# First loads in quarters, the norm vector as a partition scale, 1 MB weight transfers, constants loaded later

### What is the reference?

```python
def _rmsnorm(x, g):
    return x * lax.rsqrt(jnp.mean(x * x, axis=-1, keepdims=True) + EPS) * g

def _swiglu_ffn(h, w_in, w_out):          # w_in 1024 x 5632, w_out 2816 x 1024
    gate, up = jnp.split(h @ w_in, 2, axis=-1)
    return (jax.nn.silu(gate) * up) @ w_out

for i in range(2):
    x = x + 0.5 * _swiglu_ffn(_rmsnorm(x, ffn_norm[i, 0]), ffn_w_in[i, 0], ffn_w_out[i, 0])
    h = _rmsnorm(x, mix_norm[i])
    x = x + (_conformer_conv(h, ...) if i == 0 else _diff_attention(h, ...))
    x = x + 0.5 * _swiglu_ffn(_rmsnorm(x, ffn_norm[i, 1]), ffn_w_in[i, 1], ffn_w_out[i, 1])
```

### Which lines change?

x comes by four quarters of 256 KB, and units 0 and 1 by quarters of 256 KB, interleaved with it; all later units come by one transfer of 1 MB each, from an input in which the host has laid the units out row by row. x is turned as it lands, without the norm vector; that is now a 128 x 8 table that comes with the identity and is applied as a scale per partition where ScalarE and VectorE split the turned tile, one 128 x 128 tile at a time. The split of units 0 and 1 goes by quarters, between the tiles. TensorE runs seven products on a constant before the first turn and four behind it. The squares of x come behind unit 2. The loads of the distances, the second norm vector, the convolution's table and its output bias wait for unit 7 to be rounded.

```diff
-        consts = sb("consts", [P, P + 2 * P])
-        ident = consts[:, 0:P]
-        dist = consts[:, P:3 * P]
+        first = sb("first", [P, P + KT])
+        ident = first[:, 0:P]
+        gain0 = first[:, P:P + KT]
+        dist = sb("dist", [P, 2 * P])[:, :]
...
+        def first_turn(block, k):
+            if block == 0:
+                return (pt[:, 0, 0:P], pt[:, 1, 0:P], acc[:, 1, 0:P], acc[:, 3, 0:P])[k]
+            cols = slice(k % 2 * P, (k % 2 + 1) * P)
+            return (pg[:, k // 2, cols], pt[:, k // 2, cols], acc[:, 1 + k // 2 * 2, cols])[block - 1]
...
-            def slot_free(n, i):
+            def load(n):
                 if n >= RAW:
-                    sp.wait_ge(lo_done, 2 * (n - RAW + 1) + i * 2 * RING)
...
+                    sp.wait_ge(lo_done, 2 * (n - RAW + 1))
+                sp.dma_start(raw[n % RAW][:, :], units[n]).then_inc(raw_ready[n % RAW], 16)
+            def load_quarter(n, k):
+                cols = slice(k * BANK, (k + 1) * BANK)
+                sp.dma_start(raw[n][:, cols], units[n][:, cols]).then_inc(quarter_ready[n][k], 16)
+            def load_x(half, t):
+                cols = slice(half * BANK, (half + 1) * BANK)
+                sp.dma_start(xs[:, t, cols], x[0, t * P:(t + 1) * P, cols]).then_inc(x_loaded[half][t], 16)
+            load_x(0, 0)
+            load_quarter(0, 0)
+            load_quarter(0, 1)
+            load_x(0, 1)
+            load_quarter(0, 2)
+            load_quarter(0, 3)
+            load_x(1, 0)
+            load_x(1, 1)
+            for k in range(4):
+                load_quarter(1, k)
+            for n in range(PIECED, UNITS):
+                load(n)
...
-            pool.wait_ge(x_loaded[TT - 1], 16)
-            load_gain(1)
-            pool.dma_start(table, conv_table).then_inc(table_loaded, 16)
-            pool.dma_start(b_out, conv_b_out[0].partition_broadcast(P)).then_inc(b_out_loaded, 16)
...
+                if kind == "turn" and a == 0:
+                    pool.wait_ge(hi_done, 2 * 8)
+                    load_gain(1)
+                    pool.dma_start(dist[:, :], shape_dist).then_inc(dist_loaded, 16)
+                    pool.dma_start(table, conv_table).then_inc(table_loaded, 16)
+                    pool.dma_start(b_out, conv_b_out[0].partition_broadcast(P)).then_inc(b_out_loaded, 16)
                 if kind == "turn" and a < 4:
-                    pool.wait_ge(xg_ready, 4 * (a + 1))
+                    if a:
+                        pool.wait_ge(xg_ready, 4 * a)
                     load_gain(a + 2)
...
+                early = norm == 0
+                if n >= 4:
                     unit_ready(n, i)
-                else:
-                    pe.wait_ge(lo_done, 1)
                 hi, lo = w_hi[n % RING], w_lo[n % RING]
                 pieces = [(k, t) for k in range(4) for t in range(TT)]
-                if norm is not None:
+                if early:
+                    pieces.sort(key=lambda piece: (piece[0] // 2, piece[1]))
+                elif norm is not None:
                     pieces.sort(key=lambda piece: piece[1])
                 for j, (k, t) in enumerate(pieces):
                     if j in hooks:
                         hooks[j]()
-                    if norm is not None and k == 0:
+                    if early:
+                        block = 2 * part + t
+                        if k == 3:
+                            pe.wait_ge(a_lo_done, block + 1)
+                        else:
+                            pe.wait_ge(tile_lo_done, 3 * block + k + 1)
+                    elif norm is not None and k == 0:
                         pe.wait_ge(a_lo_done, 4 * norm + 2 * part + t + 1)
-                    if n == 0 and j == 2:
-                        unit_ready(n)
+                    if early and k % 2 == 0:
+                        pe.wait_ge(even_lo_done, 2 * n + k // 2 + 1)
+                    elif n < 4:
+                        pe.wait_ge(lo_done, 2 * n + k // 2 + 1)
                     kt = 4 * part + k
                     cols = slice(k * BANK, (k + 1) * BANK)
...
             def turn(r, half, t):
-                pe.wait_ge(xg_ready, 4 * r + 2 * half + t + 1)
+                if r:
+                    pe.wait_ge(xg_ready, 4 * (r - 1) + 2 * half + t + 1)
+                else:
+                    pe.wait_ge(x_loaded[half][t], 16)
                 if half:
                     pe.wait_ge(a_lo_done, 4 * r + t + 1)
                 for k in range(4):
-                    mm = pe.transpose(pt[:, t, k * P:(k + 1) * P],
-                                      xg[:, t, half * BANK + k * P:half * BANK + (k + 1) * P], ident)
+                    mm = pe.transpose(pt[:, t, k * P:(k + 1) * P] if r else first_turn(2 * half + t, k),
+                                      (xg if r else xs)[:, t, half * BANK + k * P:half * BANK + (k + 1) * P], ident)
                 mm.then_inc(turned, 1)
+            def warm_up(count):
+                for _ in range(count):
+                    pe.matmul(pg[:, 0, :], h_hi[:, 0, 0, 0:P], h_hi[:, 0, :, :].rearrange("p k n -> p (k n)"),
+                              start=True, stop=True)
             def enter(s, banks):
+                if s == 0:
+                    first_unit(0, 0, banks, {2: lambda: turn(0, 0, 1), 4: lambda: turn(0, 1, 0)}, norm=0)
+                    turn(0, 1, 1)
+                    first_unit(1, 1, banks, norm=0)
+                    return
...
-            pe.wait_ge(consts_loaded, 16)
+            pe.wait_ge(warm_set, 1)
+            warm_up(WARM[0])
+            pe.wait_ge(first_loaded, 16)
             turn(0, 0, 0)
+            warm_up(WARM[1])
...
-                    act.wait_ge(raw_ready[n % RAW], 32 * (n // RAW + 1) + i * (32 * RING // RAW))
+                    act.wait_ge(raw_ready[n % RAW], 16 * (n // RAW + (n % RAW >= PIECED)) + i * (16 * RING // RAW))
...
+                    def tile(half, t, k):
+                        act.wait_ge(turned, 2 * half + t + 1)
+                        kt = 4 * half + k
+                        nc.scalar.activation(a_hi[:, kt, t * P:(t + 1) * P], first_turn(2 * half + t, k), ACT.Copy,
+                                             scale=gain0[:, kt:kt + 1]).then_inc(a_hi_done if k == 3 else tile_hi_done, 1)
+                    def quarter(n, k):
+                        act.wait_ge(quarter_ready[n][k], 16)
+                        cols = slice(k * BANK, (k + 1) * BANK)
+                        nc.scalar.copy(w_hi[n][:, cols], raw[n][:, cols]).then_inc(hi_done if k % 2 else even_hi_done, 1)
+                    act.wait_ge(first_loaded, 16)
+                    tile(0, 0, 0)
+                    quarter(0, 0)
+                    tile(0, 0, 1)
+                    quarter(0, 1)
+                    tile(0, 0, 2)
+                    tile(0, 0, 3)
+                    for k in range(4):
+                        tile(0, 1, k)
+                    quarter(0, 2)
+                    quarter(0, 3)
+                    for t in range(TT):
+                        for k in range(4):
+                            tile(1, t, k)
+                    for k in range(4):
+                        quarter(1, k)
+                    round_half(2, 0)
+                    round_half(2, 1)
                     for half in range(2):
                         for t in range(TT):
                             square(s, half, t)
-                    for t in range(TT):
-                        turn(s, 0, t)
-                    for n in range(3):
-                        round_half(n, 0)
-                        round_half(n, 1)
-                    for t in range(TT):
-                        turn(s, 1, t)
...
-            act.dma_start(gain[:, 0, :], ffn_norm[0, 0].partition_broadcast(P)).then_inc(gain0_loaded, 16)
-            act.dma_start(consts[:, :], shape_consts).then_inc(consts_loaded, 16)
+            act.dma_start(first[:, :], shape_first).then_inc(first_loaded, 16)
...
-                    for half in range(2):
-                        for t in range(TT):
-                            times_gain(s, half, t)
+                    def tile(half, t, k):
+                        block, kt = 2 * half + t, 4 * half + k
+                        behind = k if block == 0 else k | 1
+                        if behind == 3:
+                            dve.wait_ge(a_hi_done, block + 1)
+                        else:
+                            dve.wait_ge(tile_hi_done, 3 * block + behind + 1)
+                        tok = slice(t * P, (t + 1) * P)
+                        nc.vector.scalar_tensor_tensor(out=a_lo[:, kt, tok], in0=first_turn(block, k),
+                                                       scalar=gain0[:, kt:kt + 1], in1=a_hi[:, kt, tok].bitcast(F32),
+                                                       op0=ALU.mult, op1=ALU.subtract) \
+                            .then_inc(a_lo_done if k == 3 else tile_lo_done, 1)
+                    def quarter(n, k):
```

(106 more changed lines are left out.)

### Where does the old version spend its time?

One profiled execution on the slowest core, in us unless ns is written; L12 is line 12 of the kernel. 1 busy time (PEld: TensorE's weight loads), 2 busy tenths in 40 slices (PEclk: granted clock), 3 DMA queues, 4 the chain that ended last, 5 costly groups with the idle time before them and its releaser, 6 DMA issues.

```text
span 996.9 us, 13078 instructions
## 1 busy us (share of the span) xinstructions
PE 965.1 (97%) x4504; PEld 797.6 (80%) x4504; DVE 779.0 (78%) x1463; ACT 479.0 (48%) x727; POOL 44.1 (4%) x64
## 2 busy tenths in 40 slices
PE   4999999999988999999999999999999899999998
PEld 3788888888977888888888888888877678888887
DVE  4897887776958787878788878786767689787873
ACT  5553544565233644435455435355767665353531
POOL 0100000010210200000000000000203000000000
PEclk9999999999989999999999999999999999999999
DMA  9966555573837457474656474645643135746431
GB/s 329 317 212 211 182 197 205 183 241 118 265 108 252 135 188 236 147 246 155 228 183 204 149 246 142 237 159 179 213 167 127 43 127 180 243 151 227 163 132 43
DMA packets 128445, 186.16 MB, mean 187 GB/s; under 512 B 5936, under 2 KB 104368, under 8 KB 128400
## 3 DMA queue, kind: packets, MB, share of 16 engines
q1 hardware_dynamic: 123744, 169.89, 50.1%
q0 software_dynamic: 4368, 14.96, 4.6%
q10 hardware_dynamic: 288, 0.72, 0.2%
HBM read 184.50 MB, written 1.05 MB: 186 GB/s over the span
## 4 chain that ended last, share of the span: by engine, by line
PE 87%; DVE 5%; DMA 3%; ACT 2%; issue 1%; POOL 1%; SPq 1%; DVEq 0%; ACTq 0%
PE pg L440 16%; PE pg L446 16%; PE pg L444 16%; PE acc L440 11%; PE acc L444 11%; PE acc L446 11%; PE acc L612 4%; DMA raw<-in_ffn_w_in 3%; DVE w_lo L1150 2%; PE pt L517 1%; POOL mix L406 1%; ACT w_hi L814 1%; SPq L324 1%; DVE mix L1425 1%; ACT mix L964 0%
## 5 line engine op out<-in xcount | busy, mean ns | idle before, releaser
L1150 DVE TENSOR_TENSOR w_lo<-raw,w_hi 128x1024 fp32r<-128x1024 f32 x320 | 374.2, 1221 | 29.2 <-ACT w_hi L814 27.9
L814 ACT CAST w_hi<-raw 128x1024 fp32r<-128x1024 f32 x320 | 315.8, 1046 | 23.5 <-DMA raw<-in_ffn_w_in 22.8
L440 PE MATMUL pg<-w_hi,a_hi 128*128 128x512 f32 x720 | 281.6, 391 | 0.0
L446 PE MATMUL pg<-w_hi,a_lo 128*128 128x512 f32 x720 | 280.5, 390 | 0.0
L444 PE MATMUL pg<-w_lo,a_hi 128*128 128x512 f32 x720 | 280.5, 390 | 0.0
L1239 DVE STREAM_TRANSPOSE mix<-hs 32x128 f32<-32x128 f32 x640 | 193.8, 303 | 9.6
L446 PEld LDWEIGHTS pg<-w_hi,a_lo 128*128 128x128 f32 x720 | 135.2, 188 | 28.2
L440 PEld LDWEIGHTS pg<-w_hi,a_hi 128*128 128x128 f32 x720 | 135.4, 188 | 27.9 <-issue 0.4
L444 PEld LDWEIGHTS pg<-w_lo,a_hi 128*128 128x128 f32 x720 | 135.3, 188 | 27.6
L1231 DVE SCALAR_TENSOR_TENSOR hs<-pg,rstd,hs 128x256 f32<-128x256 f32 x80 | 38.3, 483 | 99.4 <-ACT hs L859 99.4
L859 ACT ACTIVATE hs<-pg,rstd 128x256 f32<-128x256 f32 x80 | 37.9, 475 | 159.7 <-PE pg L446 159.7
(11 more groups left out here) (122 smaller groups left out, 619.8 us busy)
## 6 DMA issues: line engine op xcount, KB each, us to landing
raw<-in_ffn_w_in SPq DMA_DIRECT2D x176, 512.0 KB, 5.0
raw<-in_ffn_w_out SPq DMA_DIRECT2D x88, 512.0 KB, 5.7
raw<-in_attn_w_qkv SPq DMA_DIRECT2D x24, 512.0 KB, 4.7
diags<-in_conv_diags POOLq DMA_DIRECT2D x20, 512.0 KB, 4.7
raw<-in_conv_w_in SPq DMA_DIRECT2D x16, 512.0 KB, 5.4
raw<-in_conv_w_out SPq DMA_DIRECT2D x8, 512.0 KB, 4.2
raw<-in_attn_w_out SPq DMA_DIRECT2D x8, 512.0 KB, 3.8
gain<-in_ffn_norm POOLq DMA_DIRECT2D x3, 512.0 KB, 4.9
```

Of the source, the lines that this page charges most:

```text
L440: mm = pe.matmul(dst[j], stat_hi, m_hi, start=first, stop=False)
L446: mm = pe.matmul(dst[j], stat_lo, m_hi, start=False, stop=last)
L814: nc.scalar.copy(w_hi[n % RING][:, cols], raw[n % RAW][:, cols]).then_inc(hi_done, 1)
L1150: nc.vector.tensor_tensor(w_lo[n % RING][:, cols], raw[n % RAW][:, cols], w_hi[n % RING][:, cols].bitcast(F32), ALU.subtract).then_inc(lo_ ...
```

### How fast was the old version?

| what | value |
|---|---|
| median of 3 runs | 999.09 us (998.18 to 999.73) |
| profiled execution: its time, its span | 998.9 us, 996.9 us |
| busy: TensorE, VectorE, ScalarE | 965.1 us (97%), 779.0 us (78%), 479.0 us (48%) |
| DMA | 186.16 MB, mean 187 GB/s |
| TensorE busy 0 to 10, 10 to 15, 15 to 20 us | 1.74, 1.72, 5.00 us; granted clock 1.00 |
| TensorE busy 20 to 25, 25 to 30 us | 2.83, 5.00 us; granted clock 0.97, 0.69 |
| TensorE busy 30 to 40, 40 to 60 us | 10.00, 18.32 us; granted clock 1.00 |
| DMA share of 0 to 10, 10 to 25, 30 to 40 us | 0.84, 1.04 to 1.08, 1.01 |
| spacing of TensorE's 512-column products | 0.427 us from 13.5 to 17.5 us and from 24.65 to 28.05 us, else 0.227 us |
| on ScalarE near the start | square of 128x512 0.61 us, table load of the silu 1.28 us, silu of 128x256 0.47 us |
| on VectorE near the start | 128x1024 rest `w_lo` 1.22 us, gating of 128x256 0.48 us, transpose 0.302 us |
| identity landed | 8.26 us |

### What did the forecast say?

It took the start as the only place to win, bounded by ScalarE and VectorE: unit 4 at 36.3 in place of 44.2 us wins 7.9 us, less half of 1.6 us for half clock, about 7.2 us: 991.9 us, range 988.3 to 995.2.

### Did it help?

The kernel needs nearly the same time, 0.34% less.

The changed kernel takes 995.74 us (median of 8, 994.7 to 997.71) against 999.23 us before (median of 8); ratio 0.9966, 95% interval [0.9955, 0.9978]. It is 3.5 us faster, just outside the predicted range (988.3 to 995.2 us). The profiled execution has a span of 993.7 us against 996.9 us.

A forecast was written before the change was run, and what follows sets the result against it.

The forecast's parts named there:

- TensorE sets the end, and only its losses at the start can be won: Whole kernel: TensorE is busy 97% of the span and kept fed later, so time can be won only at the start.
- about 20 us are lost: Start, before: unit 4's first product waits until 44.20 us, while four units' products need 21.8 us; about 20 us lost.
- First product near 7 us, unit 1 done near 20 us: Start on TensorE: first product near 7 us in place of 13.51 us, unit 1 done near 20 us.
- Units 2 and 3 done near 31 us: TensorE before unit 4: units 2 and 3 done near 31 us, then some 5 us of waiting.
- ScalarE and VectorE end last, not TensorE: Before unit 4: the ScalarE and VectorE path ends near 36.3 us, so TensorE waits some 5 us.
- The first silus end near 26.7 us: ScalarE from 5 us on: 16 tiles, eight quarters, units 2 to 4, four squares, a 1.28 us table load; ends near 26.7 us.
- The same sum: ScalarE's work to 26.7 us, then VectorE's to near 36.3 us, in place of 44.2 us at unit 4: 7.9 us won.
- From there 9.6 us to the end of h_lo: VectorE after the silus: gating 0.5 us, transposes 4.8 us, 1.5 roundings at 2.44 us a unit, h_lo 0.61 us; near 36.3 us.
- Half clock behind the wait, counted at 0.8 us: TensorE after its idle stretch before unit 4: some eight products 0.2 us slower each, 1.6 us, of which half is taken.
- The burst of constants may hold back weights: After unit 7: 3.8 MB of constants delay weight loads; two delays reaching TensorE cost some 12 us, 1004 us; slower 0.03.

### Why was the prediction wrong?

A unit is 1 MB of weights and takes 24 products; unit 4, the fifth, is the first that needs the hidden features and so waits for `h_lo`, their rest part. The prediction was a gain of 7.2 us (991.9 us); it came to 3.5 us (995.74 us). The main cause: the start is limited by ScalarE and VectorE, and ScalarE stood waiting for turned quarters of x, so TensorE's first product came 4.7 us sooner (8.79 against 13.51 us) but its fifth unit only 3.4 us sooner (40.82 against 44.20 us), and 1.6 us of that went in products at half clock. That this chain is the limit is shown: with three turns moved ahead in TensorE's order and nothing else the kernel took 991.83 us, and with `h_lo` also made ahead of two units' roundings on VectorE 989.06 us, the second step with slightly overlapping intervals.

Point by point:

- *TensorE sets the end, and only its losses at the start can be won.* The first half held, the second missed. The refill of the three raw buffers behind the convolution was a loss too: TensorE waited 2.74 us there before and 0.31 us after, and of the 3.2 us between the two profiles at the end 1.3 us came in the convolution's stage with that refill. (The prediction's "about 20 us are lost" at the start is 22.4 us by its own numbers, 44.2 less 21.8 us; nothing else in it rests on that.) With 1 MB transfers in the old short runs the kernel took 1001.69 us, 6.0 us more than with runs of 8 KB (5.6 us by the ratios), and it was slower than before (ratio 1.0022). So without the long runs there is no net gain at all; the prediction gave them nothing, without a reason. The Trainium skill, DMA: Bandwidth & Descriptors, section Measured (HBM→SBUF, 128 partitions, SWDGE, issued from GpSimd), has the rule to batch transfers to 1 MiB or more; here, with transfers issued from SyncE, the size alone doesn't do it, since both kernels of that pair moved 1 MB at a time.
- *First product near 7 us, unit 1 done near 20 us.* Missed: 8.79 us, and unit 1 starts only at 19.96 us. A 1.28 us table load on ScalarE stood between the first turn and the first tile (5.75 to 7.03 us), and unit 1's split waited for the last turn, which stood behind all products of unit 0 (16.80 us). In the kernel before the first table load ran at 1.67 us, ahead of ScalarE's wait for x.
- *Units 2 and 3 done near 31 us.* Missed: 38.2 us. Unit 1 only started when it should have been done (5.4 us of products), and some eight of its products ran at half clock (1.7 us).
- *ScalarE and VectorE end last, not TensorE.* Held, with a smaller margin: TensorE waited 2.7 us for `h_lo`, not 5 us.
- *The first silus end near 26.7 us.* This is the step that failed: 30.9 us. The term counted ScalarE's work from 5 us on without a gap, and so put its waits for TensorE's turns at nothing. They were 4.9 us (1.83, 1.02 and 2.05 us), and behind a table load that the term left out (it had one of two) the work started at 7.05 us, 2.0 us late. The work itself was counted too high, 21.7 us against 19.0 us (a tile took 0.29 us in place of 0.35 us, half a unit's rounding 0.95 us in place of 1.05 us), which hid 2.7 us of the miss. The terms as named come to 25.8 us if the eight quarters are two units of 2.1 us and to 26.4 us at 0.61 us a quarter, not quite 26.7 us.
- *The same sum against the kernel with the turns moved ahead.* There the silus ended at 26.7 us, unit 4 started at 36.56 us (predicted 36.3) and the time was 991.83 us (predicted 991.9). This is the path that the sum described, but the agreement is in part luck: the late start (2.0 us) and 0.7 us of waits were cancelled by the 2.8 us of work counted too high, and behind unit 4 the long runs, which were counted at nothing, paid for a burst of constants and a refill (short runs cost the changed kernel 6.0 us; they weren't tried with the turns moved).
- *From there 9.6 us to the end of h_lo.* Held: 9.8 us (30.94 to 40.77 us).
- *Half clock behind the wait, counted at 0.8 us.* It was 1.6 us in the profile, granted clock 0.50 at 42 to 44 us.
- *The burst of constants may hold back weights.* It did little here: unit 8 came 2.9 us late for ScalarE and TensorE didn't wait; the diagonals cost 0.6 us. It is the long runs that bear it: with short runs and nothing else changed back, ScalarE waited 7.0 us for unit 9 and TensorE 1.3 us behind it. With the constants deferred alone on the old kernel the same unit came 7.1 us late, TensorE waited 2.5 us, and of the 5.6 us won at the fifth unit 1.6 us were left at the end of the first stage (997.5 us in all).

What each part is worth by itself is settled only in part. The long runs are worth some 6 us. The late constants win 5.6 us at the fifth unit on the old kernel but aren't needed for it with the new loads: with them early again it started as long after unit 1 as before (20.85 against 20.86 us), and the median of 997.56 us isn't clear of 995.74 us. The seven and four products on a constant: without them 996.52 us, not clear either. How much the quarters and early turns alone win wasn't tried; the loads come sooner, but the turns were placed so that ScalarE couldn't use it. Nor was a kernel tried whose first table load stands ahead of the wait for the turn.

### What carries over to other kernels?

When loads at the start get faster, follow the chain of the next engines instruction by instruction, with their waits: an engine's work summed without the waits for what TensorE does for it in between came out 4.2 us short. Count table loads too, and see whether they stand ahead of a wait or behind it. In an order fixed by the program, put the small instructions that others wait for (a turn of four 128-column tiles, 0.6 us) ahead of the long run of products, and the operand that ends a wait ahead of work done in advance. When a sum comes out right, check its terms as well: here errors of some 2.7 us each way cancelled in the kernel that the sum fitted. Look for every place where a ring of buffers is refilled from empty, since that is where long runs in HBM pay.

### What did the runs show of the hardware?

One core moved units of 1 MB in runs of 8 KB every 2.5 us behind the convolution (1.05 MB / 2.5 us, some 420 GB/s) against 2.9 to 3.3 us in runs of 1 KB, there as two transfers of 512 KB (some 335 GB/s); one transfer of 1 MB in runs of 1 KB took 4.7 and 2.8 us there. The DMA part of the three profiles between 300 and 320 us (packets, MB, share of the engines' time) sets the length of the runs apart from the size of the transfers. First 1 MB in runs of 8 KB, then 512 KB in runs of 1 KB, then 1 MB in runs of 1 KB:

```profile
q1 hardware_dynamic: 807, 5.96, 76.8%
```

```profile
q1 hardware_dynamic: 4333, 5.08, 77.3%
```

```profile
q1 hardware_dynamic: 3424, 4.23, 62.7%
```

Divided by the share, that is 7.8, 6.6 and 6.7 MB: for the same time of the engines the long runs moved 15 to 18% more, and the size of the transfer made next to no difference.

When the clock falls differs between executions of the same instructions. The changed kernel's profile kept 1.00 up to 20 us, with products 0.23 us apart, and fell to 0.50 at 22 to 24 us. Two kernels with the same order on TensorE up to there fell near 10 us and started unit 1 2.6 and 2.9 us later. Before unit 1 TensorE stood idle for 2.57 us in all three, so its idle time didn't absorb the fall: ScalarE and VectorE wait for its turns and passed the delay on. Executions of one kernel (with `h_lo` first) lay in two groups some 3 us apart with mean clocks 0.004 apart; that the fall near 10 us is what parts them is likely, as its profile is one of the slow group, but only one execution of it was profiled. The Trainium skill, TensorE: Matmul & The Clock Gate, section What's actually happening, says that the count of slow products at the start differs from run to run; these traces agree: of unit 0's products none ran at half clock in the changed kernel's profile and eight in that of the kernel with `h_lo` first.
